# A two-layer streaming encoder on one Trainium2 chip: weights of the second layer in eight pieces, a home of their own for two residual blocks, earlier turning of rows 10 and 11

## The chip, the cores and the metric

The program runs on the 8 cores of one Trainium2 chip. Each core has TensorE (PE in the profile; its weight loads are PEld), VectorE (DVE), ScalarE (ACT), GpSimd (POOL) and SyncE (SP, which only issues transfers here). Every core computes one stream of 4096 prompt rows and one stream of 32 sample rows; nothing passes between the cores. The metric is the device time of the slowest core in microseconds. The time before is 1524.51 us, the median of three runs (1523.76 to 1750.73).

## The reference, cut to what matters

```python
# layer 0: h = rmsnorm(x, g) ; proj = h @ w_in (1024 -> 3072)
u, q, k, v, g_pool, g_att = split(proj)
pool_out = trailing means of u over 2/4/8/16 rows, minus u, per-group 128x128 map, scale
att      = each 64-row chunk attends to itself and the 8 chunks before it
           softmax(q k^T / 8 + bias[clipped distance]) v          # 8 heads of 64
x1 = x + rmsnorm(concat(pool_out * silu(g_pool), att * silu(g_att)) @ w_out)
# layer 1: proj = rmsnorm(x1) @ w_in (1024 -> 5128)
q, k, v, o, z, gates = split(proj)                                # 4 heads of 256
chunkwise mLSTM: C = decay*C + (v*w)^T k ; num = a*C q + (q k^T * D) v
out = layernorm(h) * sigmoid(o) * silu(z) ;  y = x1 + rmsnorm(out @ w_out)
# the sample rows take cached k, v (512 rows), a pooling history and a state C, n, m
```

## The kernel before, in words

The prompt's 4096 rows are 32 blocks of 128 rows (numbered g). Layer 0 works on tiles of 512 rows, four blocks each, in eight rounds (NMT = 8). Layer 1 works on the 32 blocks one by one, with the sample rows as an extra chunk "s".

One function, `plan`, writes out by hand a single order of steps for both layers. All five engines walk that order; each runs only the parts of a step that are its own, and waits on counting semaphores. So an instruction that waits holds up everything behind it on its engine, and on SP and POOL everything includes the transfers that those queues issue. Inside a round, `round_items(r)` gives the dense work (eight matmuls of 512 columns each: `V`, `k`, `u`, `q`, `gp`, `ga`, `out`), and the loop spreads it between the 20 attention groups (`qk`, `pv`) by a cost of 1.73 for one dense item. `after(n, ...)` and `passed()` put a follow-up step behind n further dense items: `y` (VectorE's product with the norm's gain), `post` (its sum into the residual, then SP's store of the block to `x1d`), `mixed`. Dense results go round four PSUM banks (`pD`, `Banks.ring`), so a late evacuation by VectorE or ScalarE stops TensorE four items later.

- Rows are scaled to `h` by ScalarE (steps `sq`, `h`). Blocks 0 to 7 are turned by TensorE (`hTp`), the later ones by a DMA transpose that SP issues (`hT`). Blocks 10 and 11 are turned in round 1, in steps `h`, `ld`, `hT`, behind the steps `post` of the sample rows and of block 0. `V` of block 10 is the first to need one of them.
- Residual rows: `xq` has two slots, by the parity of the block. `("xq", g)` waits until block g-2 has been stored, then loads block g; `post` adds to it in place and SP stores it.
- `e4` makes the table of biases: two copies by VectorE, eight exponentials by ScalarE, then a product by VectorE that waits for the last exponential. `consts` loads what it reads. `wu kind` is VectorE's scaling of one weight of layer 0 (eight instructions), `V`, `k`, `q`, `u`, `gp`, `ga`; the dense items of a kind wait for it.
- `wc` casts the six weights of layer 1 to bf16 in DRAM (`w1b`) in 48 pieces. `wl kind` loads one of them (2 MB) by one transfer on POOL's queue, `ws kind kc` scales one eighth of it on VectorE, and its first use waits for all eight. v lies in `W4`, which takes memory that layer 0 used, part of it under `hTx`. `hTx` holds the turned rows of tile 1 and later stages outputs.
- `l1_order` is layer 1's part of the order, a generator that `plan` steps by `next(second)`. In the last two rounds and the last eight `out` items it gives first steps of layer 1: rows of blocks 0 to 3, then k and q of block 0, then the gates (`gate`, `g1`, `gs`, `gc`, `gm`, `ge`, `gd`, `gT`, `g4`: a chain over TensorE, VectorE and ScalarE), then the first blocks. `prepare(n)` is `sq`, `h`, `ld` of block n.
- The cached v rows go by four transfers straight into `Vr`, whose heads are 65 wide.

## Time and profile before

| | |
|---|---|
| median of three runs | 1524.51 us |
| profiled execution, its own time | 1519.95 us |
| its span on the slowest core (core 3) | 1518.4 us |
| spans of the eight cores | 1509.8 to 1518.4 us |
| PE / DVE / ACT / POOL busy | 1422.5 / 924.3 / 826.9 / 294.0 us |
| share of PE in the chain that ended last | 80% |

Busy time of an engine is the union of its instructions. Idle time before an instruction is put down to whatever released it last. The granted clock of TensorE is 1.00 at 2.4 GHz; at 1.2 GHz a matmul of 512 columns takes about twice as long. A line such as `x8` merges eight instructions of one form, so one dense item is `x8`.

### The profile page before, as it was taken

Reading aid. Unit: us, or ns where it says so; the run is one execution under the profiler, and the core shown is the slowest. Engines: PE = TensorE matmul, PEld = TensorE weight load, DVE = VectorE, ACT = ScalarE, POOL = GpSimd, SP = SyncE. Lnnn points to the kernel's source line nnn. Section 1 sums busy time; section 2 is a strip of 40 time slices with the busy share of each in tenths; the row PEclk is TensorE's granted clock in tenths of the full one; section 3 lists DMA queues with packets and bytes.
Section 4 is the critical chain, followed back from the end, with each engine's and each line's share of the span. In section 5 each row is a group of like instructions: output and inputs, shape, how many; then the busy total and the mean of one; then the engine's idle time right before and its main releaser. Section 6 shows DMA issues by size and latency. Waiting matters only on the chain.

```text
span 1518.4 us, 32371 instructions; the slowest of 8 cores (1509.8 to 1518.4 us)
## 1 busy us (share of the span) xinstructions
PE 1422.5 (94%) x10207; PEld 762.8 (50%) x10207; DVE 924.3 (61%) x2132; ACT 826.9 (54%) x1431; POOL 294.0 (19%) x551
## 2 busy tenths in 40 slices
PE   4999699999999999788999999999999999999995
PEld 2444244444444444344565656565655555554552
DVE  2456365655655556665666666657566666666664
ACT  4355365657565657455554645555556555454442
POOL 3133132414142303120111111111111111110101
PEclk9999899999999999898999999999999999999998
DMA  9937648494866567754544434352534233431223
GB/s 207 185 58 116 139 96 193 91 210 83 202 108 164 110 186 231 234 166 116 114 91 98 100 95 93 105 112 78 112 84 105 74 100 85 91 100 57 65 64 112
DMA packets 202296, 183.32 MB, mean 121 GB/s; under 512 B 156365, under 2 KB 167909, under 8 KB 201362
## 3 DMA queue, kind: packets, MB, share of 16 engines
q1 hardware_dynamic: 181986, 146.44, 37.8%
q0 software_dynamic: 20144, 34.81, 13.7%
q8 instruction: 87, 1.43, 0.4%
q14 instruction: 79, 0.65, 0.1%
HBM read 128.82 MB, written 50.79 MB: 118 GB/s over the span
## 4 chain that ended last, share of the span: by engine, by line
PE 80%; DMA 6%; DVE 4%; issue 4%; ACT 3%; POOL 2%; SPq 1%; DVEq 0%; ACTq 0%; POOLq 0%
PE pD L1750 29%; PE pD L876 13%; PE pD L1760 8%; PE pD L884 8%; PE pD L1729 5%; PE pD L891 4%; PE pS L939 3%; PE pN L1805 2%; DMA W<-h 2%; PE pN L953 2%; PE pS L1792 2%; DMA xr<-x1d 1%; DMA W<-w0in 1%; ACT ex L1119 1%; PE pD L1740 1%
## 5 line engine op out<-in xcount | busy, mean ns | idle before, releaser
L1750 PE MATMUL pD<-W,hTa 128*128 128x512 bf16 x1152 | 270.3, 384 | 6.3 <-DVE mixedT L1331 3.2
L1750 PE MATMUL pD<-W,hTb 128*128 128x512 bf16 (+1 forms) x960 | 222.6, 381 | 0.0
L876 PE MATMUL pD<-W 128*128 128x512 bf16 x896 | 207.5, 382 | 3.6 <-DVE W L1283 3.1
L1347 DVE TENSOR_TENSOR ex<-ex,E 128x512 bf16<-128x512 bf16 (+2 forms) x156 | 83.5, 536 | 163.2 <-ACT ex L1119 163.1
L1750 PEld LDWEIGHTS pD<-W,hTa 128*128 128x128 bf16 x1152 | 112.0, 99 | 130.3 <-issue 14.5
L1119 ACT ACTIVATE ex<-pS 128x1024 bf16<-128x1024 f32 (+3 forms) x156 | 154.2, 988 | 36.2 <-PE pS L939 33.6
L1750 PEld LDWEIGHTS pD<-W,hTb 128*128 128x128 bf16 (+1 forms) x960 | 91.7, 98 | 101.7 <-issue 3.8
L876 PEld LDWEIGHTS pD<-W 128*128 128x128 bf16 x896 | 84.1, 98 | 105.6 <-issue 15.6
L2132 DVE SCALAR_TENSOR_TENSOR Cf<-Cf,gsb,pN 128x257 f32<-128x257 f32 x256 | 112.2, 479 | 39.4 <-PE pN L1805 37.7
L884 PE MATMUL pD<-W 128*128 128x512 bf16 x480 | 115.2, 390 | 18.3 <-DMA W<-h 13.2
L2188 POOL TENSOR_TENSOR ln<-ln,nhalf 128x2 f32<-128x2 f32 (+1 forms) x66 | 47.0, 712 | 424.8 <-DVE ln L2110 424.8
L1946 ACT ACTIVATE junk<-pD 128x512 bf16<-128x512 f32 (+1 forms) x66 | 39.4, 596 | 161.9 <-PE pD L1760 160.7
L1760 PE MATMUL pD<-W,outT 128*128 128x512 bf16 (+1 forms) x528 | 126.1, 383 | 1.0 <-DMA outT<-outm 1.0
L891 PE MATMUL pD<-W,mixedT 128*128 128x512 bf16 x512 | 119.6, 382 | 0.0
L1925 ACT ACTIVATE Cb<-Cf,gsb 128x514 bf16<-128x514 f32 x128 | 85.4, 719 | 0.3 <-DVE Cf L2132 0.2
L1936 ACT ACTIVATE hc<-pS,ln 128x256 f32<-128x256 f32 (+1 forms) x132 | 67.0, 560 | 29.5 <-DVE ln L2116 29.5
L884 PEld LDWEIGHTS pD<-W 128*128 128x128 bf16 x480 | 44.7, 99 | 76.1 <-issue 30.3
L1847 ACT ACTIVATE ktok<-pD 128x512 bf16<-128x512 f32 (+1 forms) x66 | 39.1, 593 | 78.8 <-PE pD L1750 78.8
L1890 ACT ACTIVATE to<-pD 128x512 f32<-128x512 f32 (+1 forms) x66 | 39.4, 596 | 77.0 <-PE pD L1750 75.5
L1760 PEld LDWEIGHTS pD<-W,outT 128*128 128x128 bf16 (+1 forms) x528 | 51.5, 98 | 58.1 <-issue 4.2
L2059 DVE TENSOR_TENSOR wv<-pD,gsb 128x512 bf16<-128x512 f32 (+1 forms) x66 | 45.8, 694 | 56.5 <-PE pD L1750 56.1
L953 PEld LDWEIGHTS pN<-Vr,ex 128*128 128x128 bf16 x1200 | 56.4, 98 | 45.3 <-issue 13.7
(209 smaller groups left out, 2307.9 us busy)
## 6 DMA issues: line engine op xcount, KB each, us to landing
xq<-xp SPq DMA_DIRECT2D x32, 512.0 KB, 5.0
x1d<-xq SPq DMA_DIRECT2D x32, 512.0 KB, 4.8
xr<-x1d SPq DMA_DIRECT2D x32, 512.0 KB, 4.5
xq<-x1d SPq DMA_DIRECT2D x32, 512.0 KB, 4.8
yp<-xq SPq DMA_DIRECT2D x32, 512.0 KB, 2.6
xr<-xp SPq DMA_DIRECT2D x30, 512.0 KB, 6.4
w1b<-w1in POOLq DMA_DIRECT2D x48, 256.0 KB, 5.5
W<-w1b POOLq DMA_DIRECT2D x6, 2048.0 KB, 10.8
```

Of the source, the lines that this page charges most:

```text
L876: i = e.matmul(out=out, lhsT=w[:, kc, c * 128:(c + 1) * 128], rhs=rhs[:, kc, :], start=kc == 0, stop=kc == 7)
L884: i = e.matmul(out=bank(key)[0:nt, :], lhsT=lhs[:, kc, :], rhs=w[:, kc, :], start=kc == 0, stop=kc == 7)
L891: i = e.matmul(out=bank(key)[0:nt, :], lhsT=chunk(kc), rhs=W[:, 3, kc, hf * 512:(hf + 1) * 512], start=kc == 0, stop=kc == 7)
L953: t = e.matmul(out=pN[:, hh, i * 65:(i + 1) * 65], lhsT=ex[:, b, hh, i * 128:(i + 1) * 128], rhs=Vr[:, blk, 2 * hp + hh, :], start=j == 0 ...
L1119: e.activation(out=ex[:, b, :, c0:512], in_=pS[:, :, c0:512], func=AF.Exp, scale=0.125).then_inc(*S["a_exp"].tick(s[1:]))
L1347: e.tensor_tensor(out=x, in0=x, in1=t, op=ALU.mult).then_inc(*S["v_PT"].tick(s[1:]))
L1729: i = e.matmul(out=ring(s)[:, f4 * 128:f4 * 128 + nt], lhsT=w1("q")[:, kc, fc * 128:(fc + 1) * 128], rhs=hT1(c)[:, kc, 0:nt], start=kc == ...
L1750: i = e.matmul(out=ring(s)[0:nt, :], lhsT=hT1(c)[:, kc, 0:nt], rhs=w[:, kc, :], start=kc == 0, stop=kc == 7)
L1760: i = e.matmul(out=ring(s)[0:nt, :], lhsT=outT[:, kc, 0:nt], rhs=w[:, kc, :], start=kc == 0, stop=kc == 7)
L1925: e.activation(out=Cb[:, sl2(c), hh, :, :], in_=CF(c)[:, hh, :, :], func=AF.Copy, scale=gsb[:, par(tile_of(c)), k:k + 1]).then_inc(*S["a_C ...
L1936: i = e.activation(out=hc[0:nt, hh * 256:(hh + 1) * 256], in_=pS[0:nt, b, 0:256], func=AF.Identity, scale=ln[0:nt, 3, hh:hh + 1], bias=ln[ ...
L2132: e.scalar_tensor_tensor(out=CF(c)[:, hh, cc, :], in0=CF(c)[:, hh, cc, :], scalar=gsb[:, par(tile_of(c)), k:k + 1], in1=pN[:, cc, 0:257], ...
```

## The change: what it does

1. Start-up: `consts` is issued later (behind `ld 8`), `wu k` stands ahead of `V` of blocks 4 and 5, `sq` of the next block stands ahead of each `h`, and `e4` with `s_bias` stands behind the four `q` items of tile 0 (before: ahead of them).
2. The cached v rows are loaded whole into `W` (`cvb`), and one copy on GpSimd (`s_cv`) puts them into `Vr`.
3. Blocks 10 and 11: `h`, `ld`, `hT` of block 10 stand at the end of round 0, those of block 11 ahead of the first `out` item of round 1; the `V` items of blocks 10 and 11 move between the `out` items. In rounds 2 to 6 `h`, `ld`, `hT` of the third and fourth block each stand one dense item later.
4. Blocks 28 and 29 get their residual rows in `hTx` (`staged`), with semaphores of their own, loaded early in round 7. Blocks 30 and 31 then wait for 26 and 27. A `post` that an `xq` waits for is put ahead of it; a `post` due just ahead of a `norm` is held back.
5. `wl` loads one eighth per transfer, in 48 transfers. v's first four pieces are loaded last, once 28 and 29 are stored.
6. Round 7: k and q of block 0 stand between the `out` items, not behind the `mix` items. `gate` and `g1` stand behind the first `out` item of tile 7. Layer 1 starts with o and z of block 0, then v; `prepare(4)` and `(5)` stand behind them and `prepare(6)` behind block 1.

```diff
     def passed():
         for x in later:
             x[0] -= 1
+        due = [x for x in later if x[0] <= 0]
+        norm_next = pending and pending[0][2] == 4 and all(x[1][0] != "y" for x in due)
+        for x in due:
+            if not (norm_next and x[1][0] == "post"):
+                later.remove(x)
+                order.append((0, x[1]))
...
-            items += gp[1:2] + [("call", ("wo", 2), ("wo", 3))] + gp[2:] + [("call", ("sq", 11))]
+            items += gp[1:2] + [("call", ("wo", 2), ("wo", 3))] + gp[2:] + [("call", ("sq", 11), ("h", 10), ("ld", 12), ("hT", 10))]
...
-            line = items[:2] + go + items[2:] + [("call", ("wl", "o"), ("wl", "z"))] + outs + mixes + [("mend0",), ("call", ("wl", "v"))] + go + kq + kq + go + kq + kq
+            wl = iter([("call", ("wl", kind, kc), ("wl", kind, kc + 1)) for kind in ("o", "z") for kc in (0, 2, 4, 6)])
+            xqs = [[("call", ("xq", 4 * r - 2 + i))] for i in range(6)]
+            line = items[:2] + go + items[2:] + outs[:4] + go + kq + xqs[0] + outs[4:6] + kq + xqs[1] + outs[6:]
+            line += kq + mixes[:2] + xqs[4] + kq + mixes[2:] + xqs[5] + [("mend0",)] + go
+            line += [("call", ("wl", "v", 4), ("wl", "v", 5)), ("call", ("wl", "v", 6), ("wl", "v", 7))]
...
         if r == 1:
-            items += nxt["V"][:2] + [("out", "s", 0), ("out", "s", 1)]
+            items += nxt["V"][:2] + [("call", ("h", 11), ("ld", 13), ("hT", 11)), ("out", "s", 0), ("out", "s", 1)]
...
-        items.append(("call", ("h", g + 2), ("ld", g + 4), ("hT", g + 2)))
-        items += outs_of(r - 1, 1)
-        items.append(("call", ("h", g + 3), ("ld", g + 5), ("hT", g + 3)))
-        items += v[:half - 1] + [("call", ("xq", 4 * r - 2))] + v[half - 1:half]
+            items += v[:half] + outs_of(r - 1, 1) + v[half:] + [("call", ("xq", 4 * r - 2))]
+            v = []
+        else:
+            o = outs_of(r - 1, 1)
+            items += o[:1] + [("call", ("h", g + 2), ("ld", g + 4), ("hT", g + 2))] + o[1:] + v[:half - 1]
+            items += [("call", ("h", g + 3), ("ld", g + 5), ("hT", g + 3), ("xq", 4 * r - 2))] + v[half - 1:half]
...
-            items += go + u[:2] + [("call", ("wl", "k"))] + go + u[2:4] + go + u[4:] + uq[:2] + go + uq[2:] + go + ug[:1] + [("call", ("wl", "q"))] + wk[:1]
+            items += go + lk[:1] + u[:1] + lk[1:2] + u[1:2] + lk[2:3] + go + u[2:3] + lk[3:4] + u[3:4] + lk[4:5] + go + u[4:]
+            items += uq[:1] + lk[5:6] + uq[1:2] + lk[6:7] + go + uq[2:3] + lk[7:] + uq[3:] + go + lq[:1] + ug[:1] + wk[:1] + lq[1:2]
...
     turned(5)
+    step("wu", "k")
     dense(("V", 1, 0))
     dense(("V", 1, 1))
-    step("wu", "k")
     step("sq", 6)
     step("h", 6)
     step("ld", 8)
+    step("consts")
...
         dense(("k", 1, c))
+    for c in range(4):
+        dense(("q", 0, c))
     step("e4")
     step("s_bias")
-    for c in range(4):
-        dense(("q", 0, c))
     step("wu", "u")
...
                 if item[1:] != (4 * NMT - 1, 1):
                     next(second)
-                order.append((1, ("ws", "v", 2 * j + item[2])))
+                if j in (1, 2):
+                    order.append((1, ("ws", "v", 2 + 2 * j + item[2])))
+                elif j == 3:
+                    step("wl", "v", 2 * item[2])
+                    step("wl", "v", 2 * item[2] + 1)
...
     put(("start",))
-    put(("gate", 0))
     put(("kT", 0))
     put(("k", 1, 0))
-    put(("g1", 0))
     put(("k", 1, 1))
     put(("kT", 1))
     yield
+    put(("gate", 0))
+    put(("g1", 0))
+    yield
...
-    prepare(4)
     put(("o", 0, 0))
+    put(("ws", "v", 0))
+    put(("ws", "v", 1))
     put(("z", 0, 0))
+    wl(0, 1)
     put(("S", 0))
-    prepare(5)
+    prepare(4)
+    put(("o", 0, 1))
+    put(("ws", "v", 2))
+    put(("ws", "v", 3))
...
     kc = 0
     for s in chunk(1):
-        if s[0] not in ("k", "S"):
+        if s[0] not in ("k", "S", "sq", "h", "ld"):
...
-                        for blk in range(4):
-                            e.dma_start(out=Vr[:, 8 + blk, :, 0:64], in_=cv[blk * 128:(blk + 1) * 128, :].rearrange("p (n x) -> p n x", n=8)).then_inc(*S["d_cv"].tick(blk))
+                        q.wait_ge(*S["a_h"].at("s"))
+                        e.dma_start(out=cvb, in_=cv.rearrange("(b p) f -> p b f", p=128)).then_inc(*S["d_cv"].tick(0))
+                    elif kind == "s_cv":
+                        e.tensor_copy(out=Vr[:, 8:12, :, 0:64], in_=cvb.rearrange("p b (n x) -> p b n x", n=8)).then_inc(*S["g_set"].tick("cv"))
...
+            def x_res(g, nt=128):
+                if staged(g):
+                    n = g - (4 * NMT - 4)
+                    return hTx[:, 4 * n:4 * n + 4, :].rearrange("p k t -> p (k t)").bitcast(F32)
+                return xq[0:nt, side(g), :]
```

## Rows read from the trace of the kernel before

**Rows 1.** Busy time by stage, all of rounds 2 to 6: us, busy per engine (xinstructions), PEclk, DMA share, GB/s

```profile
190.00:560.00 370.00, 363.03 (x2506) 172.98 (x2505) 221.65 (x344) 232.35 (x356) 108.62 (x187) 1.00 0.64 143
```

**Rows 2.** Start-up in order of time, TensorE: start us, us, engine line op, [idle before <-releaser]

```profile
42.35 8.75 PE L876 MATMUL pD<-W 128*128 128x512 bf16 x32 [3.15 <-DVE W L1283]
...
64.94 7.07 PE L876 MATMUL pD<-W 128*128 128x512 bf16 x32
71.84 0.95 PE L876 MATMUL pD<-hTs,W 128*128 128x32 bf16 x32
```

**Rows 3.** Start-up in order of time, VectorE and ScalarE

```profile
35.46 0.69 DVE L1293 COPY hTx<-pD 128x1024 bf16<-128x1024 bf16 x1 [0.16 <-PE pD L916]
...
65.67 3.30 ACT L1063 ACTIVATE E<-xq,c_t 128x256 bf16<-128x256 f32 x8
...
69.07 1.23 DVE L1306 TENSOR_TENSOR E<-E,ysb 128x1024 bf16<-128x1024 bf16 x1 [6.78 <-ACT E L1063]
70.47 6.39 DVE L1283 TENSOR_SCALAR W<-W,c_t 128x512 bf16<-128x512 bf16 x24 [0.18 <-DVE E L1306]
```

**Rows 4.** DMA issues: V's weight alone, V's and k's, the bias table; KB, median us to landing

```profile
W<-w0in POOLq DMA_DIRECT2D x1, 1024.0 KB, 16.1
...
W<-w0in POOLq DMA_DIRECT2D x2, 1024.0 KB, 23.1
...
xq<-biasT SPq DMA_DIRECT2D x2, 512.0 KB, 16.9
```

**Rows 5.** Round 0 in order of time, GpSimd

```profile
102.33 0.22 POOL L1423 TENSOR_SCALAR ms<-ms 128x1 f32<-128x1 f32 x1 [6.08 <-ACT junk L1069]
```

**Rows 6.** Round 1 in order of time, TensorE

```profile
177.28 3.57 PE L884 MATMUL pD<-W 128*128 128x512 bf16 x8 [12.71 <-DMA W<-h]
180.65 2.96 PE L891 MATMUL pD<-W,mixedT 128*128 128x512 bf16 x8
```

**Rows 7.** Round 1 in order of time, SyncE's queue; last, a residual load from page part 6

```profile
164.68 0.49 SPq L1593 DMA_DIRECT2D xq<-xp  x1
...
169.80 5.48 SPq L1553 DMA_TRANSPOSE W<-h  x1
...
xq<-xp SPq DMA_DIRECT2D x32, 512.0 KB, 5.0
```

**Rows 8.** Round 2 in order of time, TensorE

```profile
257.44 1.89 PE L884 MATMUL pD<-W 128*128 128x512 bf16 x8 [0.52 <-DMA W<-h]
```

**Rows 9.** End of round 6, VectorE and GpSimd; last, the 256 KB pieces from page part 6

```profile
589.08 0.48 DVE L1976 TENSOR_SCALAR W<-W,c_t 128x1024 bf16<-128x1024 bf16 x1
...
580.01 4.45 POOL L1417 TENSOR_TENSOR tB<-tB 128x524 f32<-128x524 f32 x3
...
w1b<-w1in POOLq DMA_DIRECT2D x48, 256.0 KB, 5.5
```

**Rows 10.** Round 7 in order of time, TensorE

```profile
631.72 0.58 PE L923 MATMUL pD<-pooledT,wmixb 128*128 128x512 bf16 x1 [2.49 <-DVE ysb L1250]
635.49 3.57 PE L1750 MATMUL pD<-W,hTa 128*128 128x512 bf16 x8 [3.19 <-DVE mixedT L1331]
```

**Rows 11.** Change of layers in order of time, TensorE

```profile
651.41 1.52 PE L1740 MATMUL pD<-hTa,Wg 128*36 128x128 bf16 x24
656.81 10.52 PE L891 MATMUL pD<-W,mixedT 128*128 128x512 bf16 x48
667.91 0.62 PE L1770 MATMUL pD<-c_t,AC 4*128 4x4 f32 x8 [0.58 <-DVE ddg L2034]
...
680.70 3.16 PE L1750 MATMUL pD<-W,hTa 128*128 128x512 bf16 x8 [2.18 <-ACT to L1890]
...
696.62 0.37 PE L1805 MATMUL pN<-wv,ktok 128*128 128x257 bf16 x1 [4.11 <-DVE Cf L2132]
```

**Rows 12.** The last attention block's turning: SyncE's issue, and its landing

```profile
654.15 1.18 SPq L1564 DMA_TRANSPOSE mixedT<-att  x1
...
mixedT<-att SPq DMA_TRANSPOSE x1, 2.4
```

129 lines of the change are left out of this document (86 added, 43 removed), and 2 rows, old and new, of the table LOADS.

## Prediction

> **What bounds the kernel now.** I read the busy times first, then the busy time by stage, then the list of what TensorE waited for, and then its rows in order of time wherever it stood idle. TensorE bounds it. In rounds 2 to 6 it is busy 363.0 of 370 us at full clock [rows 1], so the steady part has at most 7 us to give, and what VectorE, ScalarE and the queues do there is covered. Outside it four places stand out: the wait for k's weight in the start-up [rows 2], the wait for turned block 10 in round 1 [rows 6], two waits at the end of round 7 [rows 10], and waits in the first blocks of layer 1 [rows 11]. Each costs twice: the matmuls behind it run at the clock's lower level for some microseconds. Eight matmuls that take 1.89 us at full clock [rows 8] took 3.57 and the next eight 2.96 behind the wait of 12.7 us [rows 6], so 1.7 + 1.1 = 2.8 us more.
>
> **Start-up: k's weight.** VectorE is free at 36.15, behind the copy of block 5's turned rows [rows 3]; eight scalings take 6.39 / 3 = 2.13 us [rows 3]. The load must be in by then: V's part landed 16.1 us after its issue and the two together have a median of 23.1, so k's landed after 30.1 us, issued before 4 us, at about 34 [rows 4]. The scaling now ends at 38.3, ahead of the first k item. The wait of 3.15 us goes, and the k phase takes 7.07 instead of 8.75 us [rows 2]: **-4.8 us**. With `sq 3` ahead of `h 2`, block 2's turning waits for one more load; I allow +0.4.
>
> **Start-up: u's weight.** This part costs time. On VectorE `wu u` stands behind `e4`, and the product of `e4` waits for the last of ScalarE's eight exponentials. Before, these ran at 65.67, under the q items, and the scaling of u began at 70.47, so that u was ready when TensorE had ended q (64.94 + 7.07) and the sample's q (71.84 + 0.95 = 72.79) [rows 2, 3]. Now ScalarE begins `e4` only when it has evacuated the fourth q item, about 0.6 us behind TensorE's q. From the end of q on: 0.6, exponentials 3.30, product 1.23 and the gap behind it, 70.47 - 69.07 = 1.40 together, and u's eight scalings 2.13: 7.4 us, plus 0.3 to the first matmul, against 0.9 us of sample work. TensorE waits 6.8 us and runs slow behind it; between 1.7 (behind 3.15 us of idleness) and 2.8 (behind 12.7), I take 2.2: **+9.0 us**. Could the wait be covered? Only if VectorE scaled u ahead of the product, and its order forbids that. The bias table comes later too: it now stands behind `ld 8`, which waits for block 6's `h`; issued by an estimate at 41 (the k phase began at 42.35 [rows 2] and that `h` lies ahead of it), with a landing of 16.9 us [rows 4] it is in by 58, ahead of its use at 68. If it took twice as long, 73, the wait would grow by 5.
>
> **Cached v rows.** Three issues fewer on POOL, one copy more. By its additions of 524 elements, 4.45 / 3 = 1.48 us [rows 9], 2048 elements cost 5.8 us at most; POOL stands idle for 6.08 us there [rows 5], and the reader comes some 20 us later. Nothing; if the cover fails, 1 us in `sq 8`.
>
> **Round 1.** Block 10's transpose was issued behind three waits of SP: for the sample's store, then its load of `xq` 1 at 164.68; block 11's ended at 175.3 [rows 7]. Now both are issued in round 0's tail and ahead of the `out` items, past all of these, and land well before 165. The 12.71 us go, and the 2.8 of clock. What is late next is the residual: block 3's load waits for block 1's store. A store and a load of 5.0 us each [rows 7], behind `post 1`, span 10 us, and only about two `out` blocks, some 8.5 us with their attention work, lie between. VectorE then waits, with `mixed` and the masks behind it; I take +1.5 us. **-14.0 us**.
>
> **Rounds 2 to 6.** The late transposes stand one dense item later, but ScalarE executes its `h` at nearly the same time, as only its own queue delays it. Norm ahead of post helps by a microsecond or two. Net -1, between -3 and +4.
>
> **Pieces at the end of round 6.** k's seventh and eighth pieces stand behind POOL's sums, which end at 584.5 [rows 9]. Two pieces (an issue is taken at 0.6, an estimate from the gaps of POOL's rows), the scale of layer 1's block 1 and the last piece end at 587.2; a piece lands in 5.5 [rows 9], so at 592.7. VectorE reached the first scaling at 589.08 [rows 9] and now waits 3.6 us; gates and masks are behind it. Four PSUM banks cover part: +2 us for TensorE. q's last pieces end about as late as its scaling: +1. Between 0 and +8. Here the Trainium skill speaks against the change: DMA: Bandwidth & Descriptors, in its rules for kernel authors, wants at least 1 MiB per transfer for full bandwidth, and its anatomy of a DMA gives about 2.0 us fixed per transfer. By that price six weights would pay 42 x 2.0 = 84 us more, if in series. The trace's pieces land in 5.5 us.
>
> **End of round 7.** With k and q of block 0 between the `out` items and blocks 28 and 29 out of `xq`, neither the PSUM wait nor `mixed` holds TensorE: -2.49 - 3.19, and -1.7 of clock: **-7.4 us**.
>
> **Gates.** Their 32 matmuls (24 took 1.52, so 2.0) lay over the turning of the last attention block, which lands at 654.15 + 2.4 = 656.55 [rows 12]; `out` began at 656.81 [rows 11]. Now it can be reached at 654.8 and waits 1.7. Then the chain of gates, 667.91 less 653.4 = 14.5 us, has five instead of six `out` items and no k items over it, and was late by 0.58 already [rows 11]. Part of it is queueing on VectorE; I take 2 of the possible 5: **+3.7 us**.
>
> **First blocks of layer 1.** ScalarE's `o` no longer stands behind `h 4`, and GpSimd's `ln` not behind `sq 6`: -2.18 and -4.11 (VectorE's updates stood behind `ln`), and 3.16 - 1.89 = -1.27 and about -1.7 of clock [rows 11], -9.3. New: v's first four pieces wait for 29's store. Its store can land about 675 (`out` of 29 ends at 664, VectorE and a store of some 5 us follow), the pieces 5.5 us later [rows 9]; with four scalings v can start at 683.8, where TensorE, having put o and z ahead, comes at about 681: +2.8 and 1.3 of clock. **-5 us**, between -9 and +4.
>
> **Sum:** -4.8 + 0.4 + 9.0 - 14.0 - 1 + 3 - 7.4 + 3.7 - 5 = -16.1, say -17 with small waits of the residual in round 7. The profiled execution took 1519.95 us, 1.5 over its span; it would take 1503, with a span of 1501.5. The runs' median is 4.6 above it: **1507.5 us**.
>
> **Rivals.** (a) *Start-up costs nothing*: for it speaks that the tables could be done early; against it the order on VectorE. Then 9 less, and 3 less if the pieces land in time: 1495. (b) *Later transposes*, the one that ends slower: in round 2 `V` waited 0.52 us for a turned block already [rows 8]. If the move by one dense item (1.9 us, 2.4 with attention) passes on in full to the last `V` of rounds 2 to 5, each pays 2.4 + 1.7 to 2.8 of clock and the features behind it as much again at most; 4 x 5 to 6 = 23: 1530. It decides from the point where the transpose's issue moves by over 1 us, as there is no slack in round 2; the other rounds show no such wait, which speaks against it. (c) *Round 1 gives nothing*: the residual chain of two slots takes the transpose's place, -14 becomes 0: 1521. For it: `post` followed within microseconds before; against it: it needs three times the delay worked out. (d) *Pieces in series*: six weights of eight pieces at 5.5 us are 264 us from 565 on, where the last is needed by 696: 133 us late, 1640. The skill's page would have it nearer to this; the spacing of issues against landings does not.
>
> **How the numbers follow.** Forecast 0.62, own range 1498 to 1517; (a) 0.13, (b) 0.12, (c) 0.10, (d) 0.03. The range runs from 1490, (a) with the best bounds, to 1530, (b): it leaves out (d), half of (b) and some tail of (a), under 2 in 10. Two per cent is 30 us, about what a measurement tells from no change: faster needs under 1494, the lower half of (a) and a tail of the forecast, 0.11; slower needs over 1555, (d) and a tail of (b), 0.04; within, 0.85.
>
> **What the profile after would show.** No TensorE idleness before k at 39, but one of 6 to 7 us before the u items with VectorE's scaling as its releaser, and ScalarE's exponentials behind q. No wait for a DMA in round 1. A VectorE wait of some 3 us for a DMA near 589. One short mixing wait or none at the end of round 7; a wait of over 2 us before the gates' transposes; a wait for v's weight in block 0. I am wrong if the u items follow q without a gap, or if round 1 shows VectorE waiting over 5 us for `xq`.

## The result, and where the time went

The changed kernel took 1533.0 us (median of 9 executions, 1527.2 to 1544.4), the kernel before, timed beside it, 1520.05. The ratio is 1.0087, with a 95% interval of 1.0067 to 1.0107: 12 to 13 us slower, where I had forecast 17 us faster. The time lies outside the range of 1490 to 1530. Timed once more beside the last experiments (e16) the ratio was 1.0077 (1.0056 to 1.0097). In some executions, whatever the kernel, the cores of a die run longer at a lower granted clock; the ratios leave these out and the medians do not.

In the profiled execution of the changed kernel (1544.4 us, span 1542.8) cores 6 and 7 ran longer than the others and at a lower clock (0.967 and 0.963, the others 0.982 to 0.986). I read cores 0, 3, 4 and 5, and the rows below are those of core 3, as the rows of before are.

To see where the time went I cut TensorE's rows at five matmuls that both kernels have: the first `out` of the sample (the start-up and round 0 lie ahead of it), the first mixing matmul of round 1, the first of round 6, the first matmul on layer 1's `outT`, and the last of all. The table has the mean over the four cores, in us, and beside it what my terms had come to. It is worked out from the starts of these matmuls.

| stretch | before | changed | difference | forecast |
|---|---|---|---|---|
| start to the sample's `out` | 151.4 | 156.4 | +5.0 | +4.6 |
| to round 1's first mixing | 40.6 | 26.3 | -14.3 | -14.0 |
| to round 6's first mixing | 362.3 | 365.6 | +3.3 | -1 |
| to layer 1's first `outT` | 167.1 | 180.1 | +13.0 | -5.7 |
| to the end | 780.3 | 780.7 | +0.4 | 0 |

Two stretches came out as worked out, one went to the upper bound, and one, from round 6's mixing through the change of layers, has the other sign and is 19 us off. The differences add up to 7.4 us, over four cores in one execution. In the timed executions of e16 the mean over all eight cores grew by 9.0 us, from 1515.0 to 1524.0, and the slowest core by 10.4, from 1520.2 to 1530.6; so the cores also lie a little further apart, by some 1.4 us.

**Start-up.** TensorE in order of time, the rows that answer to [rows 2]:

```profile
41.76 7.07 PE L943 MATMUL pD<-W 128*128 128x512 bf16 x32
...
77.55 8.42 PE L943 MATMUL pD<-W 128*128 128x512 bf16 x32 [7.03 <-DVE W L1350]
```

VectorE and ScalarE, answering to [rows 3]:

```profile
38.79 2.18 DVE L1350 TENSOR_SCALAR W<-W,c_t 128x512 bf16<-128x512 bf16 x8
...
70.30 3.30 ACT L1130 ACTIVATE E<-xq,c_t 128x256 bf16<-128x256 f32 x8
...
73.70 1.23 DVE L1373 TENSOR_TENSOR E<-E,ysb 128x1024 bf16<-128x1024 bf16 x1 [13.69 <-ACT E L1130]
75.10 6.39 DVE L1350 TENSOR_SCALAR W<-W,c_t 128x512 bf16<-128x512 bf16 x24 [0.18 <-DVE E L1373]
```

The k items run without a wait at full clock, 7.07 us. ScalarE comes to the exponentials only at 70.30, VectorE idles 13.69 us for them, and u's scaling, from 75.10 on, stands behind their product: TensorE waits 7.03 us and takes 8.42 instead of 7.07 us for the next 32 matmuls.

**Round 1.** The wait of 12.71 us for a DMA [rows 6] is gone. What TensorE waits for there now, in order of time, with the first wait for a turned block in round 2:

```profile
187.75 1.89 PE L943 MATMUL pD<-W 128*128 128x512 bf16 x8 [1.69 <-DVE ysb L1317]
...
250.93 1.89 PE L951 MATMUL pD<-W 128*128 128x512 bf16 x8 [1.77 <-DMA W<-h]
```

**Rounds 1 to 6.** TensorE's waits from 160 to 560 us (total, times, longest), and the busy time by stage that answers to [rows 1]:

```profile
PE pD L951 <- DMA W<-h: 9.7, 4, 3.5
PE pD L943 <- DVE ysb L1317: 1.7, 1, 1.7
PE pD L990 <- DVE mixedT L1398: 1.1, 1, 1.1
```

```profile
190.00:560.00 370.00, 359.23 (x2459) 171.20 (x2456) 218.51 (x339) 228.14 (x350) 102.96 (x182) 0.99 0.66 142
```

`V` now waits for turned blocks in these rounds, 9.7 us on core 3 and 4.4 on core 4; in the kernel before only 0.52 us of this kind stood in them on core 3, behind round 1's long wait [rows 8].

**Rounds 6 and 7 and the change of layers.** TensorE's waits from 560 to 740 us, largest first, of the changed kernel:

```profile
PE pD L958 <- DMA mixedT<-att: 7.0, 1, 7.0
PE pS L1006 <- ACT ex L1186: 5.9, 6, 1.6
PE pN L1883 <- DVE Cf L2213: 4.8, 4, 3.0
PE pD L990 <- DVE mixedT L1398: 4.5, 1, 4.5
PE pD L1848 <- DVE ddg L2115: 2.9, 1, 2.9
...
PE pD L1828 <- DVE W L2057: 1.4, 1, 1.4
```

Two of these are new or grown: the `out` of row block 28 waits 7.0 us for the last turned attention block, and the fourth mixing matmul waits 4.5 us (5.7 on core 4). The chain behind the second one, on VectorE and in SyncE's queue:

```profile
645.05 1.28 DVE L1325 SCALAR_TENSOR_TENSOR xq<-ysb,prs,xq 128x1024 f32<-128x1024 f32 x1 [4.15 <-DMA xq<-xp]
646.72 1.40 DVE L1398 SCALAR_TENSOR_TENSOR mixedT<-pD,c_t,gpT 128x512 bf16<-128x512 f32 x2
```

```profile
635.34 1.18 SPq L1637 DMA_TRANSPOSE mixedT<-att  x1
636.61 0.78 SPq L1675 DMA_DIRECT2D x1d<-xq  x1
639.92 0.33 SPq L1671 DMA_DIRECT2D xq<-xp  x1
...
646.83 2.78 SPq L1671 DMA_DIRECT2D xq<-xp  x2
650.88 1.22 SPq L2311 DMA_TRANSPOSE hTb<-h  x1
652.15 0.93 SPq L2298 DMA_DIRECT2D xr<-x1d  x1
653.91 2.10 SPq L1637 DMA_TRANSPOSE mixedT<-att  x1
```

`post` of 27 waits for its residual row, whose load (639.92) had to wait for the store of 25; that store was ready when VectorE ended the `post` of 25 at 627.8, but stood in SyncE's queue behind a transpose that was issued at 635.34. The mixing product stands behind this `post` on VectorE, the mixing matmul and the last attention groups behind the product. Then, within 7.1 us ahead of the last attention block's transpose (653.91), the queue issues two residual loads, `h 3`'s transpose and `ld 5`. GpSimd's queue, which the list above does not show, issues four pieces of v's weight 0.5 to 2.4 us ahead of it:

```profile
651.53 2.46 POOL L1585 DMA_DIRECT2D W<-w1b  x4 [13.93 <-DVE mixedT L1398]
```

That transpose took 7.9 us to land, where the kernel before had 2.4 [rows 12]. From the DMA view of core 3, issues at 653 to 656 us (KB, median us to landing):

```profile
W<-w1b POOLq DMA_DIRECT2D x2, 256.0 KB, 7.8
mixedT<-att SPq DMA_TRANSPOSE x1, 7.9
```

TensorE in order of time there, answering to [rows 10] and [rows 11]:

```profile
647.61 0.59 PE L990 MATMUL pD<-pooledT,wmixb 128*128 128x512 bf16 x1 [4.50 <-DVE mixedT L1398]
...
662.08 3.57 PE L958 MATMUL pD<-W,mixedT 128*128 128x512 bf16 x8 [7.04 <-DMA mixedT<-att]
665.58 2.37 PE L1818 MATMUL pD<-hTa,Wg 128*36 128x128 bf16 x24
...
680.00 0.62 PE L1848 MATMUL pD<-c_t,AC 4*128 4x4 f32 x8 [2.86 <-DVE ddg L2115]
```

Each long wait is followed by matmuls at the lower clock: 3.57 us for eight, where eight take 1.89 at full clock, and 2.37 for the 24 of the gates, where they took 1.52 [rows 11].

### The profile page after: what moved, and what is told of

It is laid out like the page before. It is cut to its first block, busy times and chain, and to the rows that moved or that the text cites. A ratio compares the mean times of both kernels' runs of the same rounds, so it can differ in the third digit from the quotient of the medians.

```text
span 1542.8 us, 32428 instructions; the slowest of 8 cores (1516.7 to 1542.8 us)
## 1 busy us (share of the span) xinstructions
PE 1448.3 (94%) x10207; PEld 770.5 (50%) x10207; DVE 926.3 (60%) x2132; ACT 827.5 (54%) x1431; POOL 309.9 (20%) x591
## 4 chain that ended last, share of the span: by engine, by line
PE 81%; DMA 6%; issue 4%; ACT 3%; DVE 3%; POOL 1%; SPq 1%; DVEq 0%; ACTq 0%; POOLq 0%
PE pD L1828 28%; PE pD L943 15%; PE pD L951 7%; PE pD L1838 7%; PE pD L958 7%; PE pD L1807 4%; PE pS L1006 3%; PE pN L1883 2%; PE pN L1020 2%; DMA W<-h 2%; PE pS L1870 2%; DMA W<-w1b 1%; PE pD L1818 1%; PE pD L1860 1%; DMA xr<-xp 1%
## 5 line engine op out<-in xcount | busy, mean ns | idle before, releaser
L943 PE MATMUL pD<-W 128*128 128x512 bf16 x896 | 215.1, 392 | 7.7 <-DVE W L1350 7.0
L958 PE MATMUL pD<-W,mixedT 128*128 128x512 bf16 x512 | 126.7, 398 | 7.5 <-DMA mixedT<-att 7.5
L951 PE MATMUL pD<-W 128*128 128x512 bf16 x480 | 117.4, 395 | 8.8 <-DMA W<-h 4.6
L2024 ACT ACTIVATE junk<-pD 128x512 bf16<-128x512 f32 (+1 forms) x66 | 39.4, 597 | 160.5 <-PE pD L1838 159.3
L958 PEld LDWEIGHTS pD<-W,mixedT 128*128 128x128 bf16 x512 | 48.3, 101 | 72.7 <-issue 30.5
```

The costliest lines, as they stand in the source:

```text
L943: i = e.matmul(out=out, lhsT=w[:, kc, c * 128:(c + 1) * 128], rhs=rhs[:, kc, :], start=kc == 0, stop=kc == 7)
L951: i = e.matmul(out=bank(key)[0:nt, :], lhsT=lhs[:, kc, :], rhs=w[:, kc, :], start=kc == 0, stop=kc == 7)
L958: i = e.matmul(out=bank(key)[0:nt, :], lhsT=chunk(kc), rhs=W[:, 3, kc, hf * 512:(hf + 1) * 512], start=kc == 0, stop=kc == 7)
```

## The experiments

All were timed in five rounds beside the kernel before. The ratios are to the kernel before. Of the stretches I give the same means over cores 0, 3, 4 and 5, from one profiled execution each, so they are coarse. Kernels whose code is the same in a stretch differ there by up to 0.9 us in the first, 7 us in the third (364.7 to 371.8 for the changed kernel, e1, e4, e6, e10, e13, e14 and e16) and 2.7 us in the fourth (178.6 to 181.3 for the changed kernel, e1, e7 and e16).

| kernel | to `out` s | to mix 1 | to mix 6 | to `outT` | median us | ratio (95%) |
|---|---|---|---|---|---|---|
| before | 151.4 | 40.6 | 362.3 | 167.1 | 1520 to 1524 | 1 |
| changed | 156.4 | 26.3 | 365.6 | 180.1 | 1533.0 | 1.0087 (1.0067 to 1.0107) |
| e1 u early | 148.7 | 26.3 | 365.9 | 180.7 | 1525.1 | 1.0032 (1.0007 to 1.0058) |
| e2 early parts | 147.4 | 26.3 | 365.5 | 166.9 | 1510.2 | 0.9941 (0.9908 to 0.9974) |
| e3 late part | 151.3 | 41.0 | 364.0 | 177.4 | 1537.5 | 1.0077 (1.0051 to 1.0102) |
| e4 home 26, 27 | 156.4 | 26.3 | 371.8 | 175.4 | 1530.3 | 1.0042 (1.0025 to 1.0058) |
| e5 pieces alone | 152.1 | 40.2 | 362.7 | 167.1 | 1522.6 | 1.0002 (0.9987 to 1.0018) |
| e6 clear tail | 156.8 | 26.3 | 368.8 | 182.9 | 1539.7 | 1.0078 (1.0054 to 1.0101) |
| e7 placement back | 156.9 | 26.3 | 362.4 | 181.3 | 1533.9 | 1.0040 (1.0017 to 1.0063) |
| e8 early and norm | 147.1 | 26.3 | 364.1 | 168.8 | 1510.5 | 0.9907 (0.9890 to 0.9924) |
| e9 u late alone | 159.3 | 40.2 | 363.6 | 166.4 | 1531.6 | 1.0057 (1.0040 to 1.0075) |
| e10 turned att first | 156.3 | 26.3 | 370.0 | 174.9 | 1528.9 | 1.0032 (1.0012 to 1.0053) |
| e11 all mended | 147.7 | 26.3 | 365.5 | 175.7 | 1516.1 | 0.9957 (0.9939 to 0.9976) |
| e12 rows 10, 11 alone | 151.8 | 26.3 | 369.1 | 167.0 | 1515.9 | 0.9940 (0.9918 to 0.9963) |
| e13 q behind att | 156.5 | 26.3 | 369.2 | 176.5 | 1531.4 | 1.0047 (1.0022 to 1.0072) |
| e14 k, q behind att | 155.9 | 26.3 | 364.7 | 178.3 | 1550.8 | 1.0061 (1.0011 to 1.0111) |
| e15 early and home | 148.2 | 26.3 | 365.4 | 166.5 | 1505.5 | 0.9895 (0.9876 to 0.9914) |
| e16 changed again | 156.0 | 26.3 | 366.7 | 178.6 | 1532.6 | 1.0077 (1.0056 to 1.0097) |

The last stretch, to the end, is 779.2 to 780.9 in every kernel and left out.

### The first four: which part loses

**e1.** The changed kernel, `e4` early again:

```diff
+    step("e4")
+    step("s_bias")
     for c in range(4):
         dense(("q", 0, c))
-    step("e4")
-    step("s_bias")
```

> The changed kernel with one thing put back: `e4` and `s_bias` stand ahead of q's items again, as before, the rest of its start-up order is kept. Theory A (the wait for u's weight is one of two losses, the other lies at the end of round 7): the 7.0 us wait ahead of the u items goes and with it about 1.5 us of lower clock, so 8.5 us less than the changed kernel's 1533, 1524.5 us, a ratio to before of 1.003. Theory B (the wait pushes TensorE of some cores into a long spell of lower clock, as on cores 6 and 7 of the changed kernel's profiled run, so that it costs far more than its own length): 15 to 20 us less, 1513 to 1518, a ratio of 0.996 to 0.998. Theory C (nothing of the loss is in the start-up): 1533.

Measured: 1525.1 us, ratio 1.0032. Theory A: the start-up stretch falls from 156.4 to 148.7, and nothing else moves. Theory B, that the wait costs much more than its length, falls.

**e2.** The kernel before, with this start-up order and these lines of the change (the old calls for blocks 10 and 11 in round 1 fall away, and the `V` items of these blocks move between the `out` items as in the change):

```diff
-            items += gp[1:2] + [("call", ("wo", 2), ("wo", 3))] + gp[2:] + [("call", ("sq", 11))]
+            items += gp[1:2] + [("call", ("wo", 2), ("wo", 3))] + gp[2:] + [("call", ("sq", 11), ("h", 10), ("ld", 12), ("hT", 10))]
...
-            items += nxt["V"][:2] + [("out", "s", 0), ("out", "s", 1)]
+            items += nxt["V"][:2] + [("call", ("h", 11), ("ld", 13), ("hT", 11)), ("out", "s", 0), ("out", "s", 1)]
```

> The kernel before with only the two early parts: the new start-up order, but with `e4` and `s_bias` ahead of q, and rows 10 and 11 turned in round 0's tail and at the head of round 1. Nothing of cached v, of rounds 2 to 6, of the pieces, of the residual rows or of layer 1. Theory A: k's weight -2.5 as the trace of the changed kernel shows on undisturbed cores, round 1 -12.6, nothing given back later: 1520 - 15 = 1505 us, ratio 0.990. Rival (round 2 and the rounds behind give back what round 1 gained, since the changed kernel had lost 4 us again by the mixing of round 2): -15 + 4 = 1509 or above, ratio 0.993; if all comes back, 1520.

Measured: 1510.2 us, 0.9941, with an interval that holds the rival's 0.993 and just misses my 0.990. In the stretches the start gains 4.0 and round 1 14.3, and rounds 1 to 6 take 3.2 more, which is within what that stretch varies.

**e3.** The changed kernel with the start-up, the placement in rounds 0 to 6 and the rule of a norm ahead of `post` as before (the reverse of e2's and e7's lines and of that rule). That a `post` goes ahead of an `xq` that waits for it stays.

> The late part alone: the changed kernel with the start-up order, round 0, round 1, the placement of the transposes in rounds 2 to 6 and the plan's rule for norm ahead of post as before. Left of the change are the pieces of all weights of the second layer, round 7's new line, the own home of rows 28 and 29, the first blocks of layer 1, and the staged cached v. Theory A: this part alone costs 9 to 13 us, 1530 to 1533, ratio 1.006 to 1.009, with TensorE waiting about 5.7 us for the mixing product and about 7 us for the last turned attention block. Rival (the end of round 7 is only late because the rounds ahead shifted against the queues): it costs under 4 us, 1520 to 1524.

Measured: 1.0077, theory A: alone, the late part costs 10.3 us in its own stretch. The wait for the turned attention block is there, 10.6 us on core 3; the one for the mixing product, which I had expected with it, is only 0.5 us there. TensorE's longest wait from 560 to 740 us, core 3:

```profile
PE pD L947 <- DMA mixedT<-att: 10.6, 1, 10.6
```

So the late part loses by itself. What shifted ahead of it decides only in which of the two places.

**e4.** The changed kernel, another pair of row blocks at home:

```diff
             def staged(g):
-                return g in (4 * NMT - 4, 4 * NMT - 3)
+                return g in (4 * NMT - 6, 4 * NMT - 5)
...
             def slot_back(g):
-                return g - 4 if g in (4 * NMT - 2, 4 * NMT - 1) else two_back(g)
+                return g - 4 if g in (4 * NMT - 4, 4 * NMT - 3) else two_back(g)
```

> The changed kernel with the own home given to the residual rows 26 and 27 instead of 28 and 29. Their loads wait for no store; 28 and 29 take the slots of 24 and 25, 30 and 31 are loaded in the tail, and v's first pieces wait for 26's and 27's stores. Theory A (the wait for the mixing product is VectorE's wait of 5.0 us for the residual row 27, whose load waits for the store of 25, with the mixing products and the last attention blocks behind it): the 5.7 us go, with some clock, and the last attention block is ready earlier: 6 to 9 us less than 1533, 1524 to 1527, ratio 1.003 to 1.005. Rival (the pieces' traffic slows every transfer there, and the wait only changes its place): 1533, with the wait for the turned attention block grown to 10 us or more.

Measured: 1530.3 us, 1.0042. Theory A had the mechanism: the wait for the mixing product is gone on cores 3 and 4. But the gain is 5 us in the stretch, at the lower edge, since the wait for the attention block grew, as the rival said, and v's weight is late too (2.7 to 5.0 us on cores 0, 3, 4 and 5, against 0.3 to 2.2 in the changed kernel; e10 below has the chain):

```profile
PE pD L959 <- DMA mixedT<-att: 9.6, 1, 9.6
...
PE pD L1829 <- DVE W L2058: 4.5, 1, 4.5
```

### The next four: pieces, queue, placement, rule

**e5.** The kernel before, each weight in eight pieces at the old place, with VectorE's wait moved to the eighth:

```diff
-                        e.dma_start(out=w1(what), in_=w1b[:, W1_KINDS.index(what)]).then_inc(*S["d_w1" + what].tick(0))
+                        for kc in range(8):
+                            e.dma_start(out=w1(what)[:, kc, :], in_=w1b[:, W1_KINDS.index(what), kc, :]).then_inc(*S["d_w1" + what].tick(kc))
```

> The kernel before with each of the six second-layer weights loaded in eight pieces, issued one behind the other at the place of its single load; nothing else. Theory A (pieces as such cost no more than GpSimd's issue time, about 8 x 0.55 us per weight against 0.6, under other work): the same as before within 3 us, ratio 0.998 to 1.002. Rival (a fixed cost for each transfer, paid in series, or a slower landing of the whole weight): 42 more transfers at some 2 us each, of which k's and v's weights would show, 10 to 80 us, ratio 1.007 or more.

Measured: 1.0002 (0.9987 to 1.0018). Theory A. The line of the page of e5:

```profile
W<-w1b POOLq DMA_DIRECT2D x48, 256.0 KB, 6.5
```

A piece of an eighth of the size lands in 6.5 us; the page of the kernel before has 10.8 us for the whole 2048 KB. Forty-two more transfers cost nothing that can be measured at this place. The last attention block's transpose has no piece near it here and lands in 2.4 us on all eight cores, as in the kernel before.

**e6.** e4 with SyncE's queue cleared; of the edit round 7's line (`h 3` and `ld 5` also move between k's and q's halves, and v's last four pieces behind the last attention group):

```diff
-            line = items[:2] + go + items[2:] + outs[:4] + go + kq + outs[4:6] + kq + outs[6:]
-            line += kq + mixes[:2] + xqs[2] + kq + mixes[2:] + xqs[3] + [("mend0",)] + go
+            line = items[:2] + go + items[2:] + outs[:4] + go + kq + outs[4:6] + kq + go + xqs[2] + outs[6:] + xqs[3]
+            line += kq + mixes[:2] + kq + mixes[2:] + [("mend0",)]
```

> The kernel of e4 with the queue kept clear ahead of the last turned attention block: layer 1's `h 3` and `ld 5` stand between k's and q's halves again as in the kernel before, the loads of rows 28 and 29 stand with `out` 26 and 27, and v's second four pieces are issued behind the last attention group, not ahead of it. Theory A (TensorE's wait of 9.0 to 9.6 us for the turned attention block in e4 is a backlog of transfers, as that transpose took 7.4 us to land in the changed kernel where it took 2.4 in the kernel before): the wait falls to 4 us or less, 5 to 7 us less than e4's 1530, 1523 to 1525, ratio 0.999 to 1.001. Rival (the transpose is late because the attention itself is late, the landing time has little to do with it): the wait stays above 7 us and the time at 1529 to 1531.

Measured: 1.0078, slower than e4, with 14.2 to 16.8 us of waiting for the turned block. My edit was wrong: `h 3` of layer 1 waits for the last mixing product, and so SyncE's queue, in order of time on core 4, stood still for ten microseconds and then issued everything at once:

```profile
642.93 0.70 SPq L1680 DMA_DIRECT2D x1d<-xq  x1
653.28 1.24 SPq L2316 DMA_TRANSPOSE hTb<-h  x1
...
659.42 4.06 SPq L1642 DMA_TRANSPOSE mixedT<-att  x1
```

The last attention block's transpose was issued at 659.42, behind seven others since 653.28 (three loads, two stores, two transposes), and TensorE had it at 670.0. The wait grew for two reasons: the transpose was issued late, and it landed after 10.3 us. The second is theory A's mechanism with the sign turned round: more transfers just ahead, a longer landing.

**e7.** The changed kernel with the later transposes at their old place; the edit acts in rounds 2 to 6, also where the expectation says 2 to 5:

```diff
-            items += o[:1] + [("call", ("h", g + 2), ("ld", g + 4), ("hT", g + 2))] + o[1:] + v[:half - 1]
-            items += [("call", ("h", g + 3), ("ld", g + 5), ("hT", g + 3), ("xq", 4 * r - 2))] + v[half - 1:half]
+            items += [("call", ("h", g + 2), ("ld", g + 4), ("hT", g + 2))] + outs_of(r - 1, 1)
+            items += [("call", ("h", g + 3), ("ld", g + 5), ("hT", g + 3))] + v[:half - 1]
+            items += [("call", ("xq", 4 * r - 2))] + v[half - 1:half]
```

> The changed kernel with the placement of the later transposes in rounds 2 to 5 as before (`h`, `ld`, `hT` of g+2 ahead of the first `out` of block 1, of g+3 right behind it), all else kept, the rule for norm ahead of post too. Theory A (V waits for turned blocks in these rounds, 4.4 us on core 4 and 9.7 on core 3 against none in the kernel before and in e2): these waits go, 3 to 6 us less than 1533, 1527 to 1530, ratio 1.005 to 1.006. Rival (the waits are paid back, as V only begins later what it would have waited for elsewhere): 1532 to 1534, ratio 1.008.

Measured: 1.0040 (1.0017 to 1.0063), against 1.0087 and, in e16, 1.0077. The waits for turned blocks fall from 9.7 and 4.4 us to 1.2 and 1.0 on cores 3 and 4, and the stretch from 365.6 to 362.4. By the ratios it is worth 5 to 7 us, by the stretch 3; the medians show nothing of it. Over all kernels the stretch has a mean of 367.8 in the eight with the new placement, 365.3 in the six with blocks 10 and 11 early and the old placement (e2, e7, e8, e11, e12, e15), and 363.2 in the four with both old. Theory A, worth some 2.5 us by these means; its size is not settled within 0 to 7 us.

**e8.** e2 with the rule of the change (`norm_next` in the plan's `passed`), and with the one that puts a `post` ahead of an `xq` that waits for it.

> The kernel of e2 (the early parts with `e4` early) with one more part of the change: the plan's rule that a norm of attention goes ahead of a due `post`. Theory A (TensorE's waits of 3.2 us for `att` in round 1 and on and some of those for `ex` go, as they are gone in the changed kernel, where the rule stands): 2 to 4 us less than e2's 1510, 1506 to 1508, ratio 0.990 to 0.992. Rival (VectorE's order is no limit there, or post comes later and its load with it): 1510, ratio 0.994.

Measured: 0.9907 (0.9890 to 0.9924), which is theory A's number, but the intervals of e2 and e8 overlap and the medians are 1510.2 and 1510.5. In the trace of core 4 TensorE's waits from 140 to 560 us for `att` (3.2 us) and `ex` (4.0 in e2) fall to 0 and 1.8, and a wait for turned blocks, 1.9, appears; on cores 0 and 5 the waits for `ex` grow from 1.8 and 2.7 to 4.7 and 3.6. Whether the rule gains stays open.

### The last two rounds: the turned attention block, and the parts alone

**e9.** The kernel before with `e4` and `s_bias` behind q (e1's edit turned round).

> The kernel before with `e4` and `s_bias` behind q's items, nothing else. Theory A (the wait for u's weight is a loss of its own, 7 us of waiting and 1.5 to 2 of lower clock, not hidden or paid back by anything): 8 to 9 us more than before, ratio 1.0055. Rival (the wait is absorbed by the long waits of round 1 and of the end of round 7, so that little of it reaches the end): under 4 us, ratio under 1.0025. Second rival (it throws cores into long spells of lower clock): 15 us or more, ratio 1.010.

Measured: 1.0057 (1.0040 to 1.0075), 8.7 us, 7.9 in its stretch: theory A, and both rivals fall. The row in order of time, core 3:

```profile
79.55 8.59 PE L876 MATMUL pD<-W 128*128 128x512 bf16 x32 [7.03 <-DVE W L1283]
```

**e10.** e4 with `h 3` and `ld 5` behind the last attention block:

```diff
-            line += kq + mixes[:2] + xqs[2] + kq + mixes[2:] + xqs[3] + [("mend0",)] + go
+            line += kq + mixes[:2] + kq + mixes[2:] + [("mend0",)]
...
+    next(second)
     step("mend")
+    for kc in range(4, 8):
+        step("wl", "v", kc)
     next(second)
```

> The kernel of e4 with the last turned attention block put ahead in SyncE's queue: layer 1's `h 3` and `ld 5` stand behind it instead of ahead, the loads of rows 28 and 29 stand with `out` 26 and 27, v's second four pieces are issued behind the last attention group. e6 had tried the same end, but its `h 3` waits for the last mixing product and so held SyncE's queue for 9.3 us, with six transfers behind it in a burst. Theory A (the turned block is late because of the transfers issued just ahead of it): TensorE's wait falls from 9.0 to 9.6 us to under 4, and the time from e4's 1.0042 to 1.000 or below, 1519 to 1524 us. Rival (it is late whatever stands ahead, as the attention is late): the wait stays at 7 or more and the ratio at 1.004.

Measured: 1.0032 (1.0012 to 1.0053) with waits of 7.9, 6.8 and 6.2 us on cores 3, 4 and 7. This is the rival's number rather than mine: it is 1.5 us better than e4, well within both intervals. The transpose, now ahead of the others in SyncE's queue, still took 6.3 us to land on core 3 and 4.6 to 5.7 on the other cores. The DMA view from 640 to 656 us has what was issued with and behind it:

```profile
W<-w1b POOLq DMA_DIRECT2D x1, 256.0 KB, 6.3
...
mixedT<-att SPq DMA_TRANSPOSE x1, 6.3
```

The one piece in this view is the last of four. GpSimd's queue had not been cleared: v's last four pieces stand behind the last attention group in the order, but GpSimd does not wait for that group and issues them ahead of the transpose (640.45), which does:

```profile
638.06 2.45 POOL L1588 DMA_DIRECT2D W<-w1b  x4 [9.99 <-PE pD L1831]
```

So theory A was tested for one queue of the two. Kernel e14 below tells neighbours ahead from neighbours behind. It has the same four pieces 0.5 to 2.4 us ahead of the transpose, and the next transfer comes only once it has landed. Core 3, issues from 638 to 642 us:

```profile
W<-w1b POOLq DMA_DIRECT2D x4, 256.0 KB, 4.4
mixedT<-att SPq DMA_TRANSPOSE x1, 4.7
```

The landing times of this transpose on all eight cores, by what is still under way when it is issued:

| still under way at its issue | kernels | us to landing |
|---|---|---|
| nothing | before, e2, e5, e8, e9, e12, e15 | 2.4 to 2.9 |
| four pieces | e14, nothing issued behind it until it lands | 4.7 to 5.2 |
| four pieces | e10, e11, e13, three or four transfers issued behind it | 4.4 to 6.3 |
| four pieces, `h 3`'s transpose, `ld 5`, at times a residual load | changed, e1, e3, e4, e7, e16 | 6.7 to 10.1 |
| seven to ten transfers | e6 | 7.5 to 10.7 |

The landing follows what is under way ahead of it, weight pieces included; transfers issued behind it add one us at most. This is read across kernels that differ in more than that: a kernel with the pieces behind the transpose was not run.

The home for rows 26 and 27, which e10, e11, e13 and e14 have from e4, brings a wait of its own. Rows 30 and 31 are then loaded into slots that the stores of 28 and 29 must clear first. VectorE waits for both, and the scalings of v's first four pieces stand behind the `post` of 31. In order of time on core 0, VectorE and then TensorE:

```profile
680.77 1.28 DVE L1328 SCALAR_TENSOR_TENSOR xq<-ysb,prs,xq 128x1024 f32<-128x1024 f32 x1 [4.72 <-DMA xq<-xp]
...
689.17 1.28 DVE L1328 SCALAR_TENSOR_TENSOR xq<-ysb,prs,xq 128x1024 f32<-128x1024 f32 x1 [5.72 <-DMA xq<-xp]
```

```profile
694.18 5.30 PE L1831 MATMUL pD<-W,hTa 128*128 128x512 bf16 x16 [6.97 <-DVE W L2060]
```

From 655 to 700 us VectorE waits for residual rows for 5.4 to 10.9 us on cores 0, 3, 4 and 5 of e10 and not at all in the changed kernel; TensorE's wait for v's weight is 7.0, 1.8, 7.0 and 4.7 us, against 1.2, 1.4, 2.2 and 0.3. The kernel before has the waits for rows 30 and 31 too, 4.5 to 6.7 us, but it has scaled all of v's weight by then.

**e11.** All four mendings on the changed kernel (e1, e4, e7, e10).

> The changed kernel with all four mendings: `e4` ahead of q, the placement of the transposes in rounds 2 to 5 as before, the own home for rows 26 and 27, and the last turned attention block ahead in SyncE's queue. Theory A (the effects add up: -8.5 for u's weight, -3 to -4 for the home of 26 and 27, -5 for the queue, -2 to -5 for the placement, against 1533): 1511 to 1514, ratio 0.993 to 0.995. Rival (the new end of round 7 has another limit that the mendings only uncover): 1518 or more, ratio 0.998 or more.

Measured: 1516.1 us, 0.9957. Over the changed kernel that is a gain of 17 us by the medians and 20 by the ratios, where the parts added up to 18.5 to 22.5. The late stretch stays at 175.7, 8.6 above before: the rival is right that something else holds it. On cores 0, 3, 4 and 5 TensorE waits 6.3 to 6.8 us for the turned attention block, with the four pieces ahead of it, 3.0 to 7.4 us for v's weight behind rows 30 and 31, and 2.8 us for the gates.

**e12.** The kernel before with e2's two lines alone.

> The kernel before with only rows 10 and 11 turned early (round 0's tail and the head of round 1). Theory A (of the wait of 10.2 to 12.7 us and its clock 12.6 went in the changed kernel, less a new wait of about 2 us for the residual): 10 to 12 us less than before, 1509 to 1511, ratio 0.992 to 0.9935. Rival (half of it comes back in round 2, since in e2 round 2 took up to 4 us longer): 6 us, ratio 0.996.

Measured: 0.9940 (0.9918 to 0.9963), 9 us, between the two. The round 1 stretch gains 14.3, and rounds 1 to 6 take 6.8 us longer, most on cores 0 and 4 (371.7 and 371.5, against 366.3 and 366.9 on 3 and 5). Of it some 2.1 us is the wait for the residual at round 1; the waits for `ex` are 0 to 3.5 us longer than before. The same lines gave 1.8 to 3.2 us in e2, e8 and e15, so that most of the rest can be this stretch's scatter; no single wait holds it.

**e13, e14.** e10 with two, then four halves of layer 1's k and q put behind the last attention group; of e13 (e14 also takes the two `kq` from between the `out` items and has `range(5)`; in both, scalings of layer 1's weights move behind `mix` items):

```diff
-            line += kq + mixes[:2] + kq + mixes[2:] + [("mend0",)]
+            line += mixes + [("mend0",)]
...
-    next(second)
+    for i in range(3):
+        next(second)
     step("mend")
```

> The kernel of e10 with the two halves of q of layer 1's block 0 behind the last attention group, k's two halves still between the `out` items. Theory A (a transfer of 4 to 5 us and its issue lie behind the last attention group whatever the queue, and the kernel before had k and q of block 0 over it; the change took them away): of the wait of 6.2 to 7.9 us for the turned block 3.6 to 3.9 us are covered, 3 to 4 remain, and with some clock the time falls by 3 to 4 us against e10's 1.0032, ratio 1.000 to 1.001. Rival (the same work only moves from ahead of the wait to behind the attention, and what it leaves is now waited for elsewhere: the attention groups at the end of round 7 wait for `ex`): wait 3 to 4 us, but the time as e10, 1.003.

> The same with all four halves, k's and q's, behind the last attention group, as in the kernel before. Theory A: the wait for the turned block falls to under 1 us, time 6 us less than e10, ratio 0.998 to 1.000. Rival: the groups of attention at the end of round 7 lose their cover in turn, with 3 to 6 us more of waiting for `ex` and the mixing product, ratio 1.002 to 1.004.

Measured: 1.0047 and 1.0061, against e10's 1.0032: the rival, both times. TensorE's waits of e13 from 560 to 740 us, core 3, in part:

```profile
PE pD L1832 <- DVE W L2061: 6.4, 1, 6.4
...
PE pD L1811 <- DVE mixedT L1402: 2.4, 1, 2.4
...
PE pD L962 <- DMA mixedT<-att: 2.1, 1, 2.1
PE pD L994 <- DVE ysb L1321: 2.0, 2, 1.5
```

and of e14:

```profile
PE pS L1010 <- ACT ex L1190: 7.9, 8, 1.5
PE pN L1024 <- DVE ex L1418: 7.1, 3, 3.9
```

The wait for the attention block fell from 7.9 us to 2.1 with two halves behind it, and with four it no longer stands among the waits; the cover works. But what was taken from between the `out` items is missed there: in e13 `ysb` and the mixing product are waited for, in e14 the masks and exponentials take 7.1 + 7.9 us, where they took 3.4 + 6.1 in e10. The wait for v's weight (5.1 to 6.4 us on cores 0, 3, 4 and 5 of e13) is no part of that: e10 had it already. The wait changes its place and the time does not fall.

**e15.** e8 with the home for rows 26 and 27 on the old end of round 7, where all of v's weight is scaled ahead of the `post` of 31.

> The kernel of e8 with the own home for the residual rows 26 and 27, put on the end of round 7 as it was before (single loads of the weights, k and q of layer 1's block 0 behind the attention, the gates as before); 28 and 29 take the slots of 24 and 25, and v's single load waits for the stores of 26 and 27. Theory A (the home by itself is good where it takes rows whose loads are waited for: the kernel before waited 2.5 us for ysb and 2.7 to 3.2 us for the mixing product there): 3 to 5 us less than e8's 1510, ratio 0.988 to 0.9895. Rival (v's load comes later for it and its wait in layer 1's block 0 takes the gain back): ratio 0.991.

Measured: 1505.5 us, 0.9895 (0.9876 to 0.9914): theory A's number, and the fastest kernel of this study. The wait for the mixing product falls from 3.4 and 2.9 us in e8 to 1.8 on cores 3 and 4, that for `ysb` stays at 2.5, the late stretch from 168.8 in e8 to 166.5. The interval overlaps e8's, so that the home gains is not shown; no loss shows.

**e16.** The changed kernel again.

> The changed kernel once more, on the same chip as e15, since e7's interval reached from 1.0017 to 1.0063 where the changed kernel had 1.0067 to 1.0107. If the placement of the transposes in rounds 2 to 5 is worth 3 to 6 us (theory A of e7), this comes to 1.007 or more; if the difference was chance, to 1.004 to 1.006.

Measured: 1.0077, in the band that speaks for theory A of e7. But e7 ran on another chip than e15 and e16, on which the changed kernel was not timed, and the intervals of e7 and e16 overlap, so it supports theory A and does not show it.

## Why the prediction was wrong

Step by step, as the prediction put them:

- **k's weight, -4.8 + 0.4.** Right in size: no wait, and the start-up stretch of e2 is 4.0 us shorter. The way there was later than I had it: the scaling began at 38.79, where I had it end at 38.3, as the copies of the turned rows ran until then, and it ended at 40.97, 0.8 us ahead of the first k item.
- **u's weight, +9.0.** Right: 7.03 us of waiting for 6.8, 1.35 of clock for 2.2, and 8.7 us alone in e9.
- **Cached v, 0.** As forecast: e3, which has it without the new start-up, needs 151.3 us to the sample's `out`, before 151.4.
- **Round 1, -14.0.** Right in its own stretch, -14.3, the residual's wait of 1.69 for my 1.5 included.
- **Rounds 2 to 6, -1 between -3 and +4.** +3.3, near the upper bound; by the means over all kernels (e7) +4.7, some 2.2 with blocks 10 and 11 early and some 2.5 with the new placement. Rival (b)'s mechanism is there, smaller: four waits of 9.7 us together on core 3, the longest 3.5, and 4.4 us on core 4, where e7 with the old placement has 1.2 and 1.0. My argument was that `h` keeps its time. For the fourth block it holds: as a mean of rounds 2 to 5 on core 3 its transpose is issued 11.9 us behind the round's first, in e7 11.7. What I left out is the landing: the third block's transpose now goes 2.7 us ahead of the fourth's, in e7 4.4, and the fourth lands after 9.6 us instead of 7.6 (cores 0, 4 and 5: 7.9 to 8.4 instead of 7.7 to 8.0). On core 3 four times 2.0 us is most of the 8.5 us of waiting that e7 takes away; on the other cores it explains less.
- **Pieces at the end of round 6, +3.** Mis-sized: nothing. VectorE reached k's pieces in time (0.18 us of waiting on core 3) and TensorE never waited for a weight there. Rival (d) falls with e5. Here the Trainium skill's rule of at least 1 MiB per transfer and its about 2.0 us fixed per transfer (DMA: Bandwidth & Descriptors, rules for kernel authors and anatomy of one DMA) did not decide: by an estimate from that figure 42 transfers more in series would cost 84 us, and the ratio is 1.0002. The trace agrees in that 256 KB took 6.5 us where eight times as much took 10.8, so most of a piece's time is not its bytes, but the pieces overlap. What pieces can cost is elsewhere: issued just ahead of a transfer that is waited for, they delay it (the table under e10), and I had no term for that.
- **End of round 7, -7.4. One of the two steps that failed.** I had argued that blocks 28 and 29 out of `xq` free the end of the round, and that k and q between the `out` items help. The 2.49 us for `ysb` did go. But TensorE waited for neither of these rows. The row it did wait for was 27, whose load hangs on 25's store, and in the new order it stood closer to the mixing product: 3.19 us became 4.5 to 5.7 (e4 removes exactly this). So the step gave about -1.2 us on core 3 instead of -7.4. I had named this chain as rival (c), but for round 1 only.
- **Gates, +3.7. The other one, and the larger.** I allowed 1.7 us until the last attention block is turned, taking 2.4 us to land from [rows 12]. TensorE came there at 655.03, the transpose was issued at 653.91 as I had it (654.15), and it took 7.9 us to land: TensorE waited 7.0 us, 5.5 of them for the longer landing, and then ran 1.7 us slower on eight matmuls and 0.85 on the gates'. With the gates' chain, 2.86 for my 0.58 + 2, the step cost some 12 us instead of 3.7. The 2.4 us hold where nothing is under way; the change put four weight pieces, `h 3`'s transpose and `ld 5` within 3 us ahead of it.
- **First blocks of layer 1, -5.** In part: the 2.18 us for `o` are gone, and `wv` costs 1.0. For `Cf`, of which I expected all to go, the longest wait was 6.0, 4.1, 6.0 and 4.1 us on cores 0, 3, 4 and 5 and is 4.7, 3.0, 2.6 and 6.9. v's weight costs 1.4 us for my 2.8; from my own terms, 675 + 5.5 and four scalings of 0.48 [rows 9], I should have had 682.4 and 1.4.

On core 3 TensorE's groups of waits that come to over 0.9 us from 560 to 740 add up to 22.0 us before and 30.1 in the changed kernel. With the clock behind them (its 1075 matmuls from round 6's mixing to `outT` were busy 149.6 us, before 145.0) that is 12.7 us, for a loss of 11.5 us of that core in the stretch. e10, e13, e14 and e11 say that no one edit of mine cures it: the late stretch was still 7.8 to 11.2 us longer than before. Two reasons are in their traces. The four weight pieces still stood ahead of the turned attention block, and the home for 26 and 27 brought the waits for 30 and 31 onto v's scalings. In e13 and e14, moreover, the cover moved to the attention block was missed where it came from. A kernel with these pieces behind that transpose, or with v scaled ahead of the `post` of 31, was not run, so what the new end of round 7 could give is open.

What the old order had, single loads, k and q behind the last attention group, the gates' matmuls ahead of `out` 28 and a quiet queue at that point, fits together; e15 keeps it, adds only the home, and shows no loss. Which of these parts matters most was not taken apart, except that the pieces by themselves cost nothing at the old place (e5).

## What to carry to other kernels

A landing time read from a trace is the price of a transfer among its neighbours there: before using it, list what the change will have under way when it is issued, on every engine's queue and not only on its own; what comes behind it mattered little here. When buffers are to be freed, find by the wait list which row is waited for, give the room to that one, and ask which rows now share the slots that are left and what stands behind their use. And work that is moved out of one gap must be booked as lost cover there: a stretch that is bound by its waits gains only if the sum of cover fits, not by the wait that one watches.

## What was not expected of the hardware

A transpose of one attention block landed after 2.4 to 2.9 us with nothing under way at its issue (seven kernels, eight cores each), 4.7 to 5.2 with four weight pieces of 256 KB issued on GpSimd's queue 0.5 to 2.4 us ahead of it (e14), and 4.4 to 6.3 with three or four more transfers issued behind it (e10, e11, e13); with a transpose and a load of 512 KB ahead besides, 6.7 to 10.1. Forty-eight transfers of 256 KB in the place of six of 2048 KB left the time as it was, 1.0002.

And in the profiled execution of the changed kernel core 6 had a mean granted clock of 0.80 of the full 2.4 GHz from 90 to 240 us. It is not a mixture of the levels of 1.2 and 2.4 GHz: in long stretches of it the granted clock is 0.81, a value between them, though TensorE was busy for 95.72 of 97 us in one. Core 3, with the same wait of 7.03 us for u's weight ahead of it, was at 1.00. Two windows of core 6, then one of core 3 (us, busy PE, PEld, DVE, ACT, POOL, PEclk, DMA share, GB/s):

```profile
87.00:117.00 30.00, 29.58 (x173) 12.51 (x169) 16.71 (x32) 13.37 (x24) 15.63 (x20) 0.81 0.20 44
143.00:240.00 97.00, 95.72 (x545) 41.31 (x543) 56.95 (x101) 50.95 (x80) 25.48 (x46) 0.81 0.55 109
```

```profile
90.00:240.00 150.00, 142.63 (x1016) 67.98 (x1015) 93.25 (x173) 89.43 (x150) 51.82 (x88) 1.00 0.60 119
```

As e9, with the same wait, costs 8.7 us and no more, such a spell is not what made the change slower, and no run here tells what set it off.
